# Loading a residual in 32x32 blocks and turning it on VectorE instead of TensorE, in a one-core encoder block

### Which function is being tuned?

```python
h = modulate(rmsnorm(x, norm_g[0]), sh1, sc1)       # sh, sc, g: columns of silu(c) @ w_ada + b_ada
x = x + 0.5 * g1 * swiglu(h, w_ffn1_in, w_ffn1_out)   # width 2816
h = modulate(rmsnorm(x, norm_g[1]), sh2, sc2)
x = x + g2 * (concat[HGRN2(h), windowed_GQA(h)] @ w_mix_out)
h = modulate(rmsnorm(x, norm_g[2]), sh3, sc3)
x = x + 0.5 * g3 * swiglu(h, w_ffn2_in, w_ffn2_out)
```

### Which lines change?

`turn_x` and `evac_x` go: 32 transposes of TensorE and 8 copies of ScalarE. `x` is loaded a second time, straight into `xT`, each tile by four DMAs whose runs are 32 floats (128 bytes). These 32 DMAs stand in SP's list between the sevens' weight loads. What they leave in `xT` is right but for each 32x32 block being turned in itself. VectorE turns the blocks, two tiles in one instruction, into a new tensor `x_turned`, after `wlo` and `alo` of the output stages 3, 7, 9 and 10, and the first FFN's `x_upd` adds `x_turned` instead of `xT`. `x_turned` lies where `h_lo` was, so each turn waits for the last of the sevens' products too. Around this, waits on the removed semaphores are replaced by waits on the norm's; one `scale_step` is moved ahead of two `first_lo`; at the start `spin(1)` becomes `spin(4)`.

```diff
+    x_turned = at("x_turned", [P, DT, TOK], f32, o_lo)
...
+        TURNED_IN = {3: 2, 7: 3, 9: 0, 10: 1}
...
+                def load_x_blocks(d):
+                    blocks = x[0].rearrange("(b j) (e a i) -> e a j b i", j=32, e=DT, i=32)[d]
+                    for a in range(4):
+                        sp.dma_start(xT[32 * a:32 * (a + 1), d, :].rearrange("p (b i) -> p b i", i=32), blocks[a]
+                                     ).then_inc(x_blocks, 16)
+
                 if with_ada:
+                    load_x_blocks(0)
                     for i in range(f.pairs - 1):
                         load_seven(i, 0)
                         load_seven(i, 1)
                         if i < DT - 2:
                             load_ada_row(i + 2)
+                        load_x_blocks(i + 1)
...
-            def evac_x(d):
-                a.wait_ge(x_tr, d + 1)
-                sc.activation(xT[:, d, :], bank[X_BANK[d]][:], ACT.Copy).then_inc(xT_act, 1)
...
             first_factor((2, 3), (quarter_acc[0][:, 0:1], quarter_acc[0][:, 1:2]))
+            scale_step(2)
             first_lo(2)
             first_lo(3)
-            for k in range(2, DT):
+            for k in range(3, DT):
                 scale_step(k)
...
-                    v.wait_ge(x_tr, DT)
+                    v.wait_ge(norms[0].rt, 2)
                     right_sums(f, range(2))
...
+                    if with_ada and j in TURNED_IN:
+                        tiles = slice(2 * TURNED_IN[j], 2 * TURNED_IN[j] + 2)
+                        v.wait_ge(x_blocks, 16 * 4 * DT)
+                        v.wait_ge(prod_done, PRODUCTS * f.units + f.prods0)
+                        ve.transpose(x_turned[:, tiles, :].rearrange("p d t -> p (d t)"),
+                                     xT[:, tiles, :].rearrange("p d t -> p (d t)")).then_inc(x_turn, 1)
...
-                    ve.scalar_tensor_tensor(xT[:, d, :], bank[d][:], gates[:, f.r, d:d + 1], xT[:, d, :],
-                                            ALU.mult, ALU.add).then_inc(x_upd[f.r], 1)
+                    if with_ada and q == 0:
+                        v.wait_ge(x_turn, len(TURNED_IN))
+                    ve.scalar_tensor_tensor(xT[:, d, :], bank[d][:], gates[:, f.r, d:d + 1],
+                                            (x_turned if with_ada else xT)[:, d, :], ALU.mult, ALU.add).then_inc(x_upd[f.r], 1)
...
             spin(4)
-            pe.wait_ge(x_loaded[0], 16)
-            turn(bank[1], x_nat, 0, (0, 1))
-            pe.wait_ge(c_step, 2)
-            turn(bank[2], x_nat, 1, (0, 1))
             pe.wait_ge(pool_set, 7)
             pe.wait_ge(bias_consts, 48)
...
-            spin(1)
-            pe.wait_ge(x_loaded[1], 16)
-            turn(bank[1], x_nat, 0, (2, 3)).then_inc(x_tr, 1)
-            turn(bank[2], x_nat, 1, (2, 3)).then_inc(x_tr, 1)
+            spin(4)
+            pe.wait_ge(c_step, 2)
...
-            pe.wait_ge(norms[0].t, 2)
-            turn_x(2)
-            pe.wait_ge(xT_act, 2)
...
-            turn_x(3)
-            turn_x(4)
             column_sums(24, scale_acc, 4)
...
-            turn_x(5)
-            turn_x(6)
             lo_hi(1, (4, 5))
             column_sums(32, ada_acc, 8)
             hi_lo(1, (4, 5))
-            pe.wait_ge(norms[0].t, 8)
-            turn_x(7)
             hi_hi(1, (6, 7))
```

More of the change, by code:

```diff
@@ L302, in build @@
         vec_step = sem("vec_step")
-        x_tr, xT_act = sem("x_tr"), sem("xT_act")
+        x_blocks, x_turn = sem("x_blocks_loaded"), sem("x_turned")
         xsq_done, xn_done, xn_tr = (sem(n) for n in ("xsq_done", "xn_done", "xn_tr"))
@@ L468, in halves @@
             return ap.rearrange("p (n two b) -> p n two b", two=2, b=b)
-        X_BANK = (1, 2, 5, 6, 4, 6, 4, 5)
+        TURNED_IN = {3: 2, 7: 3, 9: 0, 10: 1}
         XN_BANK = (4, 5, 6, 4, 5, 6, 4, 5)
@@ L817, in _ @@
             sc.activation(xn[:, 0, :], x_nat[:, 0, :], ACT.Copy, scale=rms0[:, 2, 0:1]).then_inc(norms[0].rt, 1)
-            evac_x(0)
             a.wait_ge(first_ready[6], 16)
@@ L822, in _ @@
             first_hi(1)
-            evac_x(1)
             a.wait_ge(bias_mm, 1)
@@ L830, in _ @@
             first_t(1)
-            evac_x(2)
             first_hi(2)
@@ L839, in _ @@
             sc.activation(w_hi[0][:, 4 * 2 * P:], w_first[0][:, 4 * 2 * P:], ACT.Copy).then_inc(whi_done, 1)
-            evac_x(3)
-            evac_x(4)
             first_hi(4)
@@ L866, in _ @@
                 shifted_hi(d)
-            for d in range(5, DT):
-                evac_x(d)
             def late_start():
@@ L2138, in turn @@
                 return ins
-            def turn_x(d):
-                turn(bank[X_BANK[d]], x_nat, d).then_inc(x_tr, 1)
             def turn_xn(d):
@@ L2220, in hi_lo @@
                 return ins
-            pe.wait_ge(xT_act, 1)
             pe.wait_ge(first_split, 1)
@@ L2244, in _ @@
             hi_lo(0, (2, 3))
-            pe.wait_ge(xT_act, 3)
+            pe.wait_ge(norms[0].t, 2)
             turn_xn(4)
@@ L2248, in _ @@
             lo_hi(1, (2, 3))
-            pe.wait_ge(norms[0].t, 4)
-            turn_x(3)
-            turn_x(4)
             column_sums(24, scale_acc, 4)
             hi_lo(1, (2, 3)).then_inc(first_used, 1)
-            pe.wait_ge(xT_act, 5)
+            pe.wait_ge(norms[0].t, 4)
             turn_xn(5)
@@ L2267, in _ @@
             hi_hi(1, (4, 5))
-            pe.wait_ge(norms[0].t, 7)
-            turn_x(5)
-            turn_x(6)
             lo_hi(1, (4, 5))
@@ L2282, in shift_sums @@
                 pe.wait_ge(wb_step, 16)
-                pe.wait_ge(xT_act, DT)
+                pe.wait_ge(norms[0].t, DT)
                 for i in range(4):
```

### What did one profiled run look like?

The page is one execution under the profiler, slowest core; times in us unless marked ns, Lnnn a source line. Parts: engine busy times, 40 slices in busy tenths (PEclk is TensorE's granted clock), DMA queues, the critical chain, the costliest instruction groups (busy, mean ns, idle before and its releaser), DMA issues.

```text
span 1024.4 us, 16787 instructions
## 1 busy us (share of the span) xinstructions
PE 1017.1 (99%) x6276; PEld 902.6 (88%) x6276; DVE 803.8 (78%) x1179; ACT 505.3 (49%) x778; POOL 44.5 (4%) x32
## 2 busy tenths in 40 slices
PE   9999999999999999999999999999999999999998
PEld 7888999999888888888888898888999999988886
DVE  5989889988987889878888549778988888745524
ACT  6637555555322254782635773454655555522221
POOL 0000000000000140000200000420000000000000
PEclk9999999999999999999999999999999999999999
DMA  9654343434777443822121031222233332363313
GB/s 346 238 165 150 118 143 103 147 121 174 287 269 249 134 164 94 276 83 83 42 72 32 2 83 42 83 82 83 90 116 97 107 112 93 124 246 123 123 41 83
DMA packets 101218, 133.59 MB, mean 130 GB/s; under 512 B 19217, under 2 KB 84621, under 8 KB 101046
## 3 DMA queue, kind: packets, MB, share of 16 engines
q1 hardware_dynamic: 100702, 130.76, 38.6%
q10 hardware_dynamic: 472, 2.24, 0.6%
HBM read 130.88 MB, written 4.21 MB: 132 GB/s over the span
## 4 chain that ended last, share of the span: by engine, by line
PE 91%; DVE 6%; ACT 1%; DMA 1%; issue 1%; SPq 0%; DVEq 0%; ACTq 0%
PE bank L2056 15%; PE bank L2057 14%; PE bank L2058 14%; PE bank L2332 11%; PE bank L2331 11%; PE bank L2330 11%; PE bank L2434 2%; PE bank L2535 2%; PE bank L2628 1%; DVE w_lo L1265 1%; PE bank L2521 1%; PE bank L2218 1%; PE bank L2204 1%; PE bank L2210 1%; DVE tmod L1349 1%; PE bank L2510 1%
## 5 line engine op out<-in xcount | busy, mean ns | idle before, releaser
L767 ACT ACTIVATE w_hi<-w_raw 128x2048 fp32r<-128x2048 f32 x47 | 89.9, 1914 | 203.0 <-PE bank L2058 191.4
L1265 DVE TENSOR_TENSOR w_lo<-w_raw,w_hi 128x2048 fp32r<-128x2048 f32 x47 | 109.5, 2331 | 94.0 <-ACT w_hi L767 94.0
L2330 PE MATMUL bank<-t_hi,left_hi 128*128 128x256 f32 x544 | 154.0, 283 | 0.0
L2331 PE MATMUL bank<-t_lo,left_hi 128*128 128x256 f32 x544 | 154.0, 283 | 0.0
L2332 PE MATMUL bank<-t_hi,left_lo 128*128 128x256 f32 x544 | 153.9, 283 | 0.0
L2056 PE MATMUL bank<-a_hi,w_hi 128*128 128x512 f32 x352 | 137.4, 390 | 0.3 <-DVE w_lo L1265 0.3
L2058 PE MATMUL bank<-a_hi,w_lo 128*128 128x512 f32 x352 | 137.0, 389 | 0.0
L2057 PE MATMUL bank<-a_lo,w_hi 128*128 128x512 f32 x352 | 137.0, 389 | 0.0
L2056 PE MATMUL bank<-h_hi,w_hi 128*128 128x512 f32 x336 | 133.3, 397 | 0.2 <-DVE w_lo L1265 0.2
L2058 PE MATMUL bank<-h_hi,w_lo 128*128 128x512 f32 x336 | 130.9, 390 | 0.0
L2057 PE MATMUL bank<-h_lo,w_hi 128*128 128x512 f32 x336 | 130.8, 389 | 0.0
(11 more groups left out here) (319 smaller groups left out, 1906.3 us busy)
## 6 DMA issues: line engine op xcount, KB each, us to landing
w_raw<-in_w_ffn_in SPq DMA_DIRECT2D x42, 1024.0 KB, 4.9
ada<-in_w_ada SPq DMA_DIRECT2D x24, 1024.0 KB, 5.0
w_raw<-in_w_ffn_out SPq DMA_DIRECT2D x22, 1024.0 KB, 4.9
w_raw<-in_w_mix_in SPq DMA_DIRECT2D x11, 1024.0 KB, 5.1
shift_in<-in_w_ada SPq DMA_DIRECT2D x4, 1024.0 KB, 8.8
ada_row<-in_w_ada SPq DMA_DIRECT2D x8, 512.0 KB, 4.3
x_nat<-in_x SPq DMA_DIRECT2D x2, 1024.0 KB, 6.1
scale_half<-in_w_ada SPq DMA_DIRECT2D x2, 1024.0 KB, 9.0
```

Source lines behind the costliest of these rows:

```text
L767: sc.activation(w_hi[n % 2][:], src[:], ACT.Copy).then_inc(whi_done, 1)
L1265: ve.tensor_tensor(w_lo[n % 2][:], src[:], as_f32(w_hi[n % 2][:]), ALU.subtract).then_inc(wlo_done, 1)
L2330: te.matmul(into, wh, xh[:, k, :], start=(opens and k == 0), stop=False, skip_group_check=True)
L2331: te.matmul(into, wh, xl[:, k, :], start=False, stop=False, skip_group_check=True)
```

### How fast was the old version?

| what | value |
|---|---|
| median of 3 runs | 1026.16 us (1026.09 to 1026.33) |
| the profiled execution | 1026.21 us, its span 1024.4 us |
| PE busy | 1017.1 us (99%) |
| DVE, ACT, POOL busy | 803.8, 505.3, 44.5 us |
| granted TensorE clock | 1.00 in the mean |
| q1 (SP's queue) | 130.76 MB, 38.6% of 16 engines |

### Faster or slower?

Change in run time: +0.44%.

The changed kernel takes 1030.99 us (median of 4 runs, 1030.61 to 1031.42); the kernel before, run beside it, 1026.18 us. The ratio is 1.0044, with a 95% interval from 1.0032 to 1.0056: 4.8 us slower. The profiled execution took 1030.61 us (span 1028.8), 4.4 more than the one of before.

A forecast was written before the change was run, and what follows sets the result against it. TensorE, nine tenths of the chain, was taken to bound the kernel, with the sevens' weight-load loop close behind. 1026.21 - 2.2 (start) + 5.5 (stall) = 1029.5 us; range 1023.9 to 1031.4.

The forecast's parts named there:

- D: Delay of one weight load by a block group in SP's list: 1.2 us taken, between 1.0 and 1.5; issue alone 0.4.
- the room: Slack in the sevens before late weights stop TensorE: 0.9 before product 3, 0.67 from the first round, 0.03 per later round.
- The start: First 70 us: removed transposes give 2.63 us, late `scale_acc` and `ada_acc` lose 0.1 and 0.3; gain 2.2.
- The four spins, taken at 0: Start: `spin(4)` for `spin(1)` costs 0, since second weights wait for their transfer anyway; other end +1.2 us.
- The transposes, hidden: Output stages 3, 7, 9, 10: four VectorE instructions of 1.245 us, hidden in its waits; 5.0 without that cover.
- The loop with 0.03 us of room: Sevens: the round `first_row`, row load, weights, `first_row` takes 20.14 us without waits, against a pair's 20.17.
- rival (c): Reads of 128 bytes as dear as those of 256: D = 2.3, stall 12.1, time 1036.1 us; chance 0.07.
- The stall: TensorE stopped in the sevens by six late weight loads: 6 D - 1.72, with D = 1.2 5.5 us.
- The sum: Whole kernel: profiled 1026.21, minus 2.2 at the start, plus 5.5 in the sevens, gives 1029.5 us.
- (a): Loop only a little late: D between 0.4 and 1.0, stall 0.7 to 4.3, time 1024.7 to 1028.3; chance 0.24.
- (b): Loads stay hidden, TensorE never stops: 1024.0 us, at best 1023.6; decides from D below 0.3; chance 0.17.
- The signs: Profile after: no `x_nat` transposes, pairs about 21.2 us, `kept` waits; wrong if TensorE's first new wait is elsewhere.

The follow-up runs named there:

- experiments 1: Changed kernel with x-block groups 1 to 6 moved ahead of the row load, into SP's wait for `first_row`: 1025.65 us, ratio 0.9990.
- experiment 2: Changed kernel with only groups 4 to 6 moved ahead of the row load, 1 to 3 left in the loop: 1027.09 us, ratio 1.0006.
- experiment 6: Changed kernel with groups 1 to 6 ahead of the row load, and `scale_step(2)` back behind `first_lo(3)`: 1025.50 us, ratio 0.9995.
- experiment 8: As experiment 3, with six spins for four ahead of the bias matmul and three for four behind it: 1024.76 us, ratio 0.9979.
- experiment 5: As experiment 3, with all four VectorE transposes in stage 10, ahead of the first residual addition: 1027.06 us, ratio 1.0008.
- experiment 3: Changed kernel with groups 1 to 6 and the next pair's first weight load all issued ahead of the row load: 1024.69 us, ratio 0.9983.
- experiment 4: Four kernels (e2, e11, e10, e14) with other DMA forms in the place of the changed kernel's groups 1 to 6: 1024.83 to 1037.42 us.
- e2: Changed kernel with groups 1 to 6 as four 64-KB DMAs each, 32 partitions, in 2-KB runs: 1032.12 us, ratio 1.0065.
- e11: Changed kernel with groups 1 to 6 as one 256-KB DMA each, 128 partitions, in 2-KB runs: 1026.47 us, ratio 1.0002.
- e10: Changed kernel with fifteen sixteenths of groups 1 to 6 ahead of the row load, four DMAs totalling 16 KB left in the loop: 1024.83 us, ratio 0.9985.
- e14: Changed kernel with groups 1 to 6 as four 64-KB DMAs each, 128 partitions, in 512-byte runs: 1037.42 us, ratio 1.0113.

### Why was the prediction right, step by step?

- **Direction and time.** 1029.5 was forecast, 1030.99 measured, inside the range; the forecast's mechanism, loads that come late once a round and add up to a stall, is the one that experiments 1 and 2 show. Two sizes in the stall were off, D and the room, and their errors pull against each other, so that the total came this near is in part luck. (With D = 1.5 the forecast's own sum ends at 1031.3, not 1031.2.)
- **The start.** 2.2 forecast, 2.22 measured, with the two late inputs as named. The weight loads wait 0.27 for `scale_acc` and 0.38 for `ada_acc`; in the chain that costs 0.10 and 0.22 (forecast 0.1 and 0.3). With the first sums 0.09 later, 2.63 - 0.32 - 0.09 = 2.22. The reorder of `scale_step(2)` is worth 0.58, not 0.75 (experiment 6).
- **The four spins, taken at 0.** Right for the profiled execution (the first sums end 0.09 later). What the step did not see: the turns that left had stood in the wait for `relb`, and without them the lower clock comes more often (27 of 78 executions against 8 of 87, experiment 8). Those executions are some 1.5 us longer. In the four runs of the changed kernel it does not show (0.999 to 1.000), so it is no part of the 4.8.
- **The transposes, hidden.** Right: no price in the stretch, and 1.9 without the cover (experiment 5).
- **The loop with 0.03 us of room.** Right in kind: late by D in each round with a group, not late in those without (experiment 2), and with the loop cut TensorE still takes as long (experiment 3). The 0.03 is wrong. Once VectorE is late, it takes 12.99 or 13.00 from the weights to the next row's issue in all five rounds (137.74 - 124.75, 159.09 - 146.09); before it took 12.99 to 13.76, because it had small idle times that the 20.14 counted as work. With the 6.98 from the row's issue to VectorE (six rounds) a round takes 19.97, so the room is 0.20 in 20.17.
- **D, the term that was mis-sized.** 1.2 taken, 1.44 measured, near the upper bound of 1.5 (engines in order). The lower bound, 0.4 for the issues alone, measured 0.56. The picture behind the upper one, that the run length sets it, is wrong: longer runs were no cheaper (experiment 4). So that 1.44 came near 1.5 is luck. The dear reads of rival (c), D = 2.3, were not seen. The Trainium skill, "DMA: Bandwidth & Descriptors", section "Bandwidth", gives 0.95 us for 64 KB in a DMA issued from GpSimd. By an estimate from that figure D would be 3.8; the trace does not agree: 1.44. The Trainium skill says descriptor-dominated of transfers under 64 KB; the prediction said it of transfers of 64 KB.
- **The stall.** 6 D - 1.72 with the measured D gives 6.9; measured 6.22, so the room was 2.4 and not 1.72. With D as the mean of all six rounds it is 6 x 1.47 - 6.22 = 2.6, and the other kernels give the same: 6 x 1.54 - 6.68, 6 x 0.82 - 2.35, 6 x 0.49 - 0.45 and 6 x 1.87 - 8.61 (e2, e11, e10, e14) are 2.5 to 2.6; for three groups, 3 x 1.46 - 2.32 = 2.1. Which parts were read too small, the traces show. The room of the loop is 5 x 0.20 and not 5 x 0.03. Product 3 can open 1.05 after the weights and opened 2.12 after them (148.61 - 146.49): 1.07 and not 0.9 (the prediction's own 148.61 - 0.2 - 147.89 is 0.5 and not 0.4). With the 0.67 of the first round, 1.07 + 0.67 + 1.0 = 2.7.
- **The sum** with measured terms: 1026.21 - 2.22 + 6.22 = 1030.21. The profiled execution took 1030.61; the remaining 0.4 lies behind the first residual addition (658.73 to the end of the span, 658.34 before; the other kernels, with the same code there, have 658.3 to 658.9).
- **Rivals.** (a) needed a D of 1.0 or less, (b) one below 0.3. What (b) hoped for, that less contention pays for the later issue, is there but too small: the weights are issued 2.07 later, and land 6.0 after it instead of 6.6. With D = 0.56 (e10) the stall nearly vanishes.
- **The signs.** No transposes of `x_nat`, the waits for `kept`, 2 us of block issues behind the row, longer waits in VectorE, output waits shorter by 1.14 (forecast 1.25), all came; a pair takes 21.2 to 21.6 where 21.2 was forecast. One sign of being wrong came as well: TensorE's first new wait is at the start, 0.29 for `relb` ahead of the bias matmul (7.42). It is no part of the loss, since the first sums end only 0.09 later.

### What carries over to other kernels?

Before a load goes into a queue's list, look for the instruction behind it in that list: if that is a load which a loop waits for, the new one costs its issue and its transfer in every round, as soon as the room of the loop is used up. The same loads are free at a place where the queue waits anyway, so move them there first. An instruction that is taken out of a wait may have been what kept the engine busy in it: read the granted clock as well as the chain.

### What did the hardware show that I had not expected?

SP's issue takes 0.43 to 0.51 us a DMA in the loop, nearly independent of its runs (32 to 512), and 0.80 to 0.91 (3.18 to 3.62 for four, experiments 1 and 3) where the four follow a 1-MB load at once. Four DMAs of 64 KB put the next load back by 1.44 to 1.93 us, one of 256 KB by 0.82. The Trainium skill, "Perfetto Trace Analysis", section "DMA Optimizations", advises to batch small transfers into larger ones; its example, 2 KB into 4 or 8 KB, is far below the sizes here, and this case points the same way. TensorE's granted clock fell from 2.4 to 1.2 GHz for some 3 us around an idle time of only 0.9 to 1.2 us at the start, in some executions, and in others it did not after 1.29 (the profiled execution of experiment 3).
